# Recurrent output scaled on VectorE inside attention, four output weights split one head pair sooner, two constant matmuls at the first turn

**Profiler page.** One profiled execution on the slowest core, in us unless ns is written; L12 is line 12 of the kernel. 1 busy time (PEld: TensorE's weight loads), 2 busy tenths in 40 slices (PEclk: granted clock), 3 DMA queues, 4 the chain that ended last, 5 costly groups with the idle time before them and its releaser, 6 DMA issues.

```text
span 2061.1 us, 29345 instructions
## 1 busy us (share of the span) xinstructions
PE 1924.8 (93%) x9946; PEld 1493.8 (72%) x9946; DVE 1328.4 (64%) x2591; ACT 1086.5 (53%) x2014; POOL 370.4 (18%) x326
## 2 busy tenths in 40 slices
PE   7999989999999999999489999899999999999991
PEld 4689658888787777776347896588887877777770
DVE  2566668888555766666355566688885658666664
ACT  3435358788211666666333444587881126666660
POOL 1000250000001233333120003400000012333330
PEclk9999989999999999999789999899999999999996
DMA  6023201213125999998640232021122269999978
GB/s 258 31 92 127 62 0 32 62 32 113 62 102 200 378 347 361 368 368 306 262 171 31 96 123 62 1 49 45 32 113 81 104 254 361 356 368 368 365 253 325
DMA packets 118608, 366.87 MB, mean 178 GB/s; under 512 B 19178, under 2 KB 27988, under 8 KB 118484
## 3 DMA queue, kind: packets, MB, share of 16 engines
q1 hardware_dynamic: 98900, 327.50, 44.7%
q0 software_dynamic: 18432, 33.60, 4.3%
q10 hardware_dynamic: 1152, 4.19, 0.5%
HBM read 323.28 MB, written 75.50 MB: 193 GB/s over the span
## 4 chain that ended last, share of the span: by engine, by line
PE 83%; DVE 7%; issue 3%; DMA 2%; ACT 2%; POOL 2%; PEldq 0%; ACTq 0%; SPq 0%; another core or an unknown queue 0%; POOLq 0%; DVEq 0%
PE PS L2184 16%; PE PS L1864 12%; PE PS L2205 10%; PE PS L2138 9%; PE PS L2030 7%; PE PS L2004 7%; PE PS L1832 5%; PE PS L2017 4%; PE PS L2169 3%; DVE mem L1433 1%; DMA mem<-in_exp_w 1%; PE PS L1948 1%; PE PS L1810 1%; PE PS L2084 1%; PE PS L1824 1%
## 5 line engine op out<-in xcount | busy, mean ns | idle before, releaser
L1697 DVE TENSOR_TENSOR w_up_low<-mem,w_up_high 128x2048 fp32r<-128x2048 f32 x128 | 287.6, 2289 | 195.5 <-ACT w_up_high L1062 195.4
L981 ACT ACTIVATE mem<-mem 128x1024 f32<-128x1024 f32 (+7 forms) x288 | 221.1, 770 | 85.4 <-DVE mem L1433 85.3
L1433 DVE CUSTOM_DVE_ANT_0 mem<-PS,mem 128x1024 f32<-128x1024 f32 (+7 forms) x288 | 210.6, 755 | 71.6 <-PE PS L2004 57.4
L1062 ACT ACTIVATE w_up_high<-mem 128x2048 fp32r<-128x2048 f32 x128 | 237.5, 1906 | 27.1 <-DMA mem<-in_exp_w 27.0
L2205 PE MATMUL PS<-mem 128*128 128x512 f32 x512 | 232.0, 596 | 2.5 <-ACT mem L1081 2.5
L2030 PEld LDWEIGHTS PS<-mem 128*128 128x128 f32 x1728 | 216.8, 192 | 21.8 <-issue 10.6
L671 POOL TENSOR_SCALAR mem<-mem 128x1 f32<-128x1 f32 (+3 forms) x90 | 22.2, 246 | 1145.1 <-ACT mem L926 401.6
L2184 PE MATMUL PS<-w_up_high,rows_high 128*128 128x512 f32 x512 | 223.0, 436 | 0.6 <-DVE rows_low L1705 0.5
L2030 PE MATMUL PS<-mem 128*128 128x64 f32 x1728 | 215.4, 270 | 0.0
L2184 PE MATMUL PS<-w_up_high,rows_low 128*128 128x512 f32 x512 | 200.2, 391 | 0.0
L2184 PE MATMUL PS<-w_up_low,rows_high 128*128 128x512 f32 x512 | 199.4, 389 | 0.0
(11 more groups left out here) (283 smaller groups left out, 3654.5 us busy)
## 6 DMA issues: line engine op xcount, KB each, us to landing
mem<-in_exp_w SPq DMA_DIRECT2D x192, 1024.0 KB, 15.3
mem<-y_rows SPq DMA_DIRECT2D x32, 512.0 KB, 7.8
mem<-in_w_in SPq DMA_DIRECT2D x6, 1536.0 KB, 7.0
k_stack<-qk_parts SPq DMA_DIRECT2D x36, 256.0 KB, 4.3
q_stack<-qk_parts SPq DMA_DIRECT2D x36, 256.0 KB, 6.4
out<-mem SPq DMA_DIRECT2D x2, 4096.0 KB, 15.0
mem<-in_w_out SPq DMA_DIRECT2D x16, 512.0 KB, 8.0
mem<-out SPq DMA_DIRECT2D x16, 512.0 KB, 4.3
```

Source lines behind the costliest of these rows:

```text
L981: A(v, v, ACT.Exp, bias=mxs[:, k:k + 1], scale=-1.0, accum_out=sums[:, k:k + 1]).then_inc(a_exp, 1)
L1062: A(w_up_hi[b % 2][c].bitcast(F32R), w_up[b % 4][c], ACT.Copy).then_inc(m_wh, 1)
L1433: V.tensor_tensor_reduce(Pm[u % NPM][m][:, 0:nk], PS[:, (s % 2) * 1024:(s % 2) * 1024 + nk], (mask if kind else dist)[:, SEQ - nk:SEQ], -1 ...
L1697: V.tensor_tensor(w_up_lo[b % 4][c].bitcast(F32R), w_up[b % 4][c], w_up_hi[b % 2][c], ALU.subtract).then_inc(m_wl, 1)
```

**Timings so far.**

| | before |
|---|---|
| median of 3 runs | 2064.55 us (2064.23 to 2065.88) |
| profiled execution: its time, its span | 2063.05 us, 2061.1 us |
| TensorE (PE) busy | 1924.8 us, 93% |
| VectorE (DVE), ScalarE (ACT), GpSimd (POOL) busy | 1328.4, 1086.5, 370.4 us |
| GpSimd multiply of `yl` (L700), median of one | 2.502 us |
| GpSimd scaling of `yl` (L703), median of one | 2.884 us |
| VectorE's waits for L703 | 11.0 us in 2 waits |
| mean granted clock of TensorE, 284 to 310 us | 0.74 |
| 310 to 330 us: PE, DVE busy of 20 us | 20.00, 15.37 |
| 480 to 500 us: PE, DVE, ACT busy of 20 us | 19.97, 17.02, 15.99 |
| split of one block: ACT high part (L1016), DVE rest (L1498), mean | 1.058, 1.218 us |
| `combine` of 128x1024 (L1452) at 299.34 us | 1.28 us |
| four score matmuls of 96x512 at 309.59 us | 1.67 us |

**Reference program.**

```python
# D_MODEL 1024, SEQ 1024, DEPTH 2; 6 differential heads, 6 latent (MLA) heads, LRU_WIDTH 256
hn = rms_norm(x, norm1_g[l]); proj = hn @ w_in[l]
y = h * gelu(gate)                       # recurrent group (RG-LRU), h from a scan over time
y_lru = rms_norm(y, lru_out_g[l])        # (SEQ, 256)
# differential attention, per head: two softmax maps, p = p0 - lam * p1, o = p @ v
y_diff = rms_norm(o, sub_g) * (1 - lambda_init)
# latent attention, per head: q, k normed and rotated, one softmax map, o = p @ v
y_mla = rms_norm(o_mla, out_g)
x = x + concat(y_lru, y_diff, y_mla) @ w_out[l]
x = x + hierarchical_moe(rms_norm(x, norm2_g[l]), ...)   # 32 experts, top 2
```

**Patch.** The four GpSimd steps on `yl` become two VectorE steps that multiply by both factors at once, after units 8 and 10 of attention. Output weight blocks 4 to 7 are loaded after the scores of the fourth pair and split in units 72 to 78 (the fifth pair); blocks 0 to 3 are loaded where all eight were and split in units 87, 89, 93 and 94. The places of the high parts are exchanged to suit. After the first scores of each layer's attention TensorE runs two matmuls on constants.

```diff
+WO_AT = {4: 72, 5: 74, 6: 76, 7: 78, 0: 87, 1: 89, 2: 93, 3: 94}
+WO_ORDER = sorted(WO_AT, key=WO_AT.get)
+WO_OF = {u: k for k, u in WO_AT.items()}
...
-        WO_HI = [76, 80, 84, 88, 92, 48, 52, 96]
+        WO_HI = [92, 48, 52, 96, 76, 80, 84, 88]
... SyncE
+                def load_out(k):
+                    src = w_out[bass.ds(l, 1), k * P:k * P + P, :].rearrange("o p c -> (o p) c")
+                    sp.dma_start(w_out_sb[k][:, 0, :], src).then_inc(s_wout, 16)
+                for k in range(4, KC):
+                    load_out(k)
                 sp.wait_ge(pe_s, MAPS_BEFORE[PAIR * (DH - 1)])
...
-                for k in range(KC):
-                    src = w_out[bass.ds(l, 1), k * P:k * P + P, :].rearrange("o p c -> (o p) c")
-                    sp.dma_start(w_out_sb[k][:, 0, :], src).then_inc(s_wout, 16)
+                for k in range(4):
+                    load_out(k)
... GpSimd
-                pool.wait_ge(l_dv, L_INV)
-                for f in range(2):
-                    nc.gpsimd.tensor_tensor(yl[:, f, :], yl[:, f, :], l_t3[:, 0, :], ALU.mult).then_inc(pl_yl, 1)
-                for f in range(2):
-                    pool.wait_ge(pl_yl, f + 1)
-                    nc.gpsimd.tensor_scalar(yl[:, f, :], yl[:, f, :], prm[:, R_LOUT + f:R_LOUT + f + 1], None,
-                                            ALU.mult).then_inc(pl_yl, 1)
... ScalarE
-                    j = u - PAIR * (DH - 1) - 7
-                    if 0 <= j < KC:
-                        if j == 0:
-                            act.wait_ge(s_wout, 16 * KC)
-                        if WO_HI[j] in (52, 96):
-                            act.wait_ge(pe_s, MAPS_BEFORE[NU])
-                        A(wo_hi[j].bitcast(F32R), w_out_sb[j], ACT.Copy).then_inc(a_wh, 1)
+                    if u in WO_OF:
+                        k = WO_OF[u]
+                        act.wait_ge(s_wout, 64 if k >= 4 else 128)
+                        act.wait_ge(pe_s, MAPS_BEFORE[NU if k in (2, 3) else PAIR * (DH - 1) if k < 2 else PAIR * (DH - 2)])
+                        A(wo_hi[k].bitcast(F32R), w_out_sb[k], ACT.Copy).then_inc(a_wh, 1)
...
-                act.wait_ge(pl_yl, 4)
+                act.wait_ge(dv_yl, 2)
... VectorE
+                def scale_lru(f):
+                    V.scalar_tensor_tensor(yl[:, f, :], yl[:, f, :], prm[:, R_LOUT + f:R_LOUT + f + 1], l_t3[:, 0, :],
+                                           ALU.mult, ALU.mult).then_inc(dv_yl, 1)
...
-                dve.wait_ge(pl_yl, 4)
                 dve.wait_ge(s_bias, 32)
+                dve.wait_ge(l_dv, L_INV)
...
+                    if u in (8, 10):
+                        scale_lru(u // 2 - 4)
...
-                    j = u - PAIR * (DH - 1) - 8
-                    if 0 <= j < KC:
-                        dve.wait_ge(a_wh, NWI + j + 1)
-                        V.tensor_tensor(wo_lo[j].bitcast(F32R), w_out_sb[j], wo_hi[j], ALU.subtract).then_inc(dv_wl, 1)
+                    if u - 1 in WO_OF:
+                        k = WO_OF[u - 1]
+                        dve.wait_ge(a_wh, NWI + WO_ORDER.index(k) + 1)
+                        V.tensor_tensor(wo_lo[k].bitcast(F32R), w_out_sb[k], wo_hi[k], ALU.subtract).then_inc(dv_wl, 1)
... TensorE; idle_matmuls(n, b) runs n matmuls of 128x384 on constants into PSUM bank b
                 for u in range(AHEAD):
                     scores(u)
+                idle_matmuls(2, 6)
                 for u in range(NU):
```

More of the change, by code:

```diff
@@ L445, in build @@
         L_EXP, L_TANH, L_ROOT, L_SQUARE = 1, 2, 4, 5
-        a_qr, a_xh, dv_xl, pe_wf, pl_yl = (
+        a_qr, a_xh, dv_xl, pe_wf, dv_yl = (
             sem(n) for n in ("qk_root", "xn_high", "xn_low", "w_in_high_free", "lru_normed"))
```

**Outcome.** The kernel needs nearly the same time, 0.31% less.

The changed kernel takes 2057.24 us (median of 6 runs, 2055.68 to 2061.79) against 2064.39 us before in the same measurement: 7.15 us less, a ratio of 0.9969 with an interval of 0.9959 to 0.9979. The forecast was 2049 us, a gain of 15.5 us.

The account below looks back on a forecast made before the run. GpSimd, through VectorE, was taken to bound the kernel as attention opens, later TensorE. 5.9 + 1.5 + 1.3 - 0.7 = 8.0 us a layer, 16 in two, 15.5 kept: 2049 us, 8 times in 10 between 2043 and 2055.

Parts of the forecast that it names:

- The wait for GpSimd: Start of each layer's attention: with the scaling off GpSimd, the first bias pass begins 5.9 us earlier.
- The clock and the constant matmuls: Start of attention: shorter idle and two constant matmuls recover most of 2.1 us in slow scores, net 1.5 us a layer.
- The splits: Four split pairs moved to the fifth pair: 1.3 us saved in the last units, 0.7 us lost as lag.
- The rival that the forecast feared: Fifth pair: VectorE overfilled by earlier splits starves TensorE, clock drops, over 8 us a layer lost, about 2070 us; slower 0.02.
- The scaling on VectorE hides: In attention, two VectorE scaling steps of about 1.28 us should hide where TensorE is full and VectorE is not.

**Why the prediction was wrong by half.**

The kernel became 7.15 us faster (2057.24 us; ratio 0.9969, 0.9959 to 0.9979), where 15.5 us were forecast. The main cause is the two constant matmuls after the first three units' scores. Without them, and with all else of the change, the kernel took 2049.31 us; with four in their place 2062.34 us; with two, but ahead of the first scores, 2049.72 us. The 7.9 us between the change and the kernel without them are most of the 8.35 us that the forecast was off. That the kernel without them lands on the 2049 us forecast for the whole change is in part chance, as of the forecast's terms the one for the splits was not won there, and the one for the clock in one layer of two.

**The wait for GpSimd: right.** The forecast was that taking the scaling of the recurrent output off GpSimd starts the first bias pass 5.9 us earlier, from two terms: rotation steps of 1.84 and 2.28 us going back to 0.56 and 0.26, which moves the scores, and VectorE's wait of 5.50 us for GpSimd giving way to a shorter one for these scores. Measured from the rotation of tile 6, the pass came 6.05 us earlier in each layer (in the first, 295.19 to 289.08 us, less a lead of 0.06): 3.30 us from the steps, which took 0.56 and 0.26 us, and 2.75 us from the wait, which fell from 5.50 to 2.75 us. With the scaling moved and nothing else the kernel took 2051.68 us against 2063.95 us before, 12.3 us less, which is twice 6.05 us to 0.2 us.

The Trainium skill, page "SBUF — State Buffer", section "Who interferes with whom", says that a VectorE instruction with two SBUF inputs contends with a GpSimd instruction that reads SBUF, over a port pair that is an exclusive lock, and that the order of issue decides which of the two blocks. The trace before agrees for the two slowed steps: each started after one of GpSimd's two multiplies had started, and they ended at 287.21 and 289.53 us, just after these at 286.80 and 289.41 us. A third step, at 289.45 us, started 0.05 us after a GpSimd scaling and still took its usual 0.24 us, so it was not held. The lines of the kernel before (L700 the two multiplies, L703 the two scalings, L1394 the third step):

```profile
284.45 4.96 POOL L700 TENSOR_TENSOR mem<-mem 128x1024 f32<-128x1024 f32 x2
...
289.40 5.76 POOL L703 TENSOR_SCALAR mem<-mem 128x1024 f32<-128x1024 f32 x2
289.45 0.24 DVE L1394 TENSOR_TENSOR mem<-mem 128x96 f32<-128x96 f32 x1
```

**The clock and the constant matmuls: this step failed.** The fourth unit's scores took 3.78 us at a low clock, where 1.67 us were usual later. The forecast was that the constants and the shorter idle stretch bring back most of these 2.1 us, 1.5 us a layer net of the constants' own delay. Instead the first turn came later: from the first bias pass to the fourth unit's, 7.12 us before became 9.08 and 8.95 us in the two layers, a loss of 1.96 and 1.83 us.

Two things were wrong in it. First, the constants stand in the way. The clock was already at half (1.2 GHz) from 291.0 us, and the constants, at 292.00, ran at that level: 2.87 us instead of the 1.46 us that they took ahead of the scores at full clock. The fourth unit's scores, which VectorE needed next, stood behind them and started at 294.67 us; without the constants they started 3.16 us after the first bias pass, with them 5.59 us. The forecast had priced the delay as a small deduction and had not asked which scores wait behind the constants.

Second, there was little to bring back. The forecast laid the fall of the clock to VectorE's wait for GpSimd, but it fell at 291.0 us both with that wait and with it gone. It did return sooner without GpSimd's work: with the scaling moved alone and no constants it stood at half for 6.8 us in each layer, against 13.7 us before, and with the constants for 6.8 us as well. But the fourth unit's scores still lay in that stretch: with the scaling moved alone they took 3.78 us, and from the first bias pass to the fourth unit's it was 7.12 us, both as before. Even to the last bias pass of the layer it was 217.4 us in both layers, against 217.7 and 217.4 us before. The stretch to the fourth unit's pass fell to 6.04 us in one layer of the change without the constants, where the clock fell 4.1 us after the first bias pass; in its other layer, where the clock fell 1.7 us after it, it was 7.12 us again.

**The splits: right about the end, too small about the middle.** Four of eight splits, moved to units 72 to 78, were to save 1.3 us in the last units and cost 0.7 us in the fifth pair. They saved 1.5 and cost 1.6 us: nothing a layer, where 0.6 was forecast. In units 72 to 80 VectorE was busy for 23.84 of 25.50 us, and TensorE waited. The move alone took 2064.45 us against 2063.95 us before (1.0002, 0.9992 to 1.0012). The rival that the forecast feared, TensorE starved in the fifth pair until the clock drops, is not in the trace of the changed kernel; it is in the one trace of the move alone, for 3.4 us in each layer, an execution of 2068.26 us among ten from 2062.21 to 2068.73 us.

**The scaling on VectorE hides: right.** Two steps of 1.27 us fall between units 8 and 11. The lead over the kernel before is 4.54 us ahead of them, at the scores of 305.05 us, and 4.43 us when unit 72 is reached.

**The sum.** Per layer 6.05 us from the start, less 1.96 and 1.83 us for the constants, makes 4.1 and 4.2 us, where 8.0 were forecast; two layers give 8.3 us. Of the 3.8 us a layer that are missing, 3.4 are the clock and the constants (1.5 us gained in the forecast, 1.9 us lost) and 0.6 the splits; the start gave 0.15 us more than forecast. The measured 7.15 us are 1.2 us below the 8.3. The profile after shows where such a rest can go, though no run isolated it: during expert routing the clock stood at half for 13.7 us in each layer, against 10.2 and 3.4 us before, and between the last bias pass and TensorE's first work for the experts its lead shrank from 4.3 to 3.2 us in the first layer and from 4.9 to 1.8 us in the second. Likewise the 7.9 us between the change and the change without constants are 4.9 us in the first turn (9.08 less 6.04, 8.95 less 7.12) and 3 us elsewhere; with four constants the half clock in routing was 6.8 us in each layer, so the constants do not set it, and the cause of these 3 us stays open. That the constants cost time is beyond it: in all 25 runs with constants behind the first scores the kernel took 2055.48 us or more, in all 12 with the scaling moved and no constants there 2053.91 us or less. With the scaling alone 2051.68 us were measured, with scaling and split move 2049.31 us; the times of the two overlap, and the move is not credited with the difference.

**What to carry to other kernels.**

A filler on an engine that works in order delays whatever stands behind it: here two matmuls that ran for 2.87 us at the half clock started the next scores 2.43 us later. Name the next instruction and what waits for it before adding one, and put the filler where the engine already waits for another engine. A shorter time at the low clock is no gain by itself: here half of it went away, and the scores that counted lay in the half that stayed. Work taken off GpSimd can pay twice, once as the wait that ends and once in VectorE steps that ran beside it. Work moved from a full stretch into one where the helper engines are nearly full came back here as the same loss. Read their busy time in the new place with the work added: VectorE was busy for 19.45 of 23.90 us there, and four split rests of 1.22 us make it, by estimate, 24.3 us.

**What was not expected of the hardware.**

The constant matmuls are not seen to change how long the clock stood low at the start of attention: 6.8 us in both layers with them, 6.8 us in both with the scaling moved alone, and 3.4 and 6.8 us in the change without them. With the two ahead of the first scores it was 3.4 us in both layers, and one trace does not tell whether that is their doing; with four behind the scores it was 6.8 us and another 3.4 us in both. What went with a longer stretch was GpSimd's work: 13.7 us in both layers of the kernel before, and of the kernel with the splits moved alone. The busy time by stretch, from the fall of the clock to its return, shows TensorE busy for 9.63 of 13.60 us in the kernel before (first line), and for 6.28 of 6.80 us in the kernel after, with the constants in it, at a clock of 0.50 in both:

```profile
291.00:304.60 13.60, 9.63 (x23) 6.00 (x24) 6.08 (x16) 6.32 (x14) 4.16 (x2) 0.50 0.00 0
291.00:297.80 6.80, 6.28 (x10) 3.18 (x11) 2.86 (x11) 2.89 (x10) 0.00 (x0) 0.50 0.00 0
```

The same routing code ran at half clock for different lengths in the traces. In the kernel after it was all of this stretch, in both layers:

```profile
649.40:663.10 13.70, 12.64 (x31) 8.53 (x32) 9.31 (x27) 3.71 (x2) 3.75 (x2) 0.50 1.02 412
1670.00:1683.60 13.60, 12.45 (x31) 8.54 (x32) 9.37 (x28) 3.71 (x2) 3.60 (x2) 0.50 1.03 409
```

In the kernel before the second layer's routing had a mean clock of 0.88 over 13.6 us. Six runs of the changed kernel spread over 6.1 us, nearly the size of the gain, so single spans do not compare at that scale. The longest had a mean granted clock of 0.967 and the shortest of 0.970; only the longest has a trace, so that routing makes the spread is not shown.
